# Regrouping the tokens of the channel projections: five groups of 400, 384, 384, 384 and 512 in place of 16 and four of 512

## The edit

The first group now has the 16 meta tokens and the first 384 others, three groups have 384 and the last has 512. The extra units that held all 16-token parts in one bank are gone; each half's x projection has 30 units in place of 25, the LRU's 40 in place of 36, each one group wide. `GRP_END` is the last tile of each group, and `XAT` places two units of a group behind each of its last tile and the two tiles after. `FILL` and `TRS` are redrawn for the new counts. The evacuations follow the same groups (cut here: the branches for the 16-token units go). The LRU's gate units keep their four pieces of 512.

```diff
--- before.py
+++ after.py
@@ -17,7 +17,8 @@
 EPS = 1e-6
 KB = 1024
 C_Z, C_X, C_B, C_C, C_DT, C_LG, C_LX = 0, 1024, 2048, 2304, 2560, 2576, 3600
-GRP = [(0, 16)] + [(16 + 512 * j, 512) for j in range(4)]
+GRP = [(0, 400), (400, 384), (784, 384), (1168, 384), (1552, 512)]
+GRP_END = [3, 6, 9, 12, 16]
 
 
 def toff(i):
@@ -336,16 +337,16 @@
         s_out = [sem("out_stored%d" % i) for i in range(2)]
 
 
-        XU = [(ct, gi) for gi in range(1, 5) for ct in range(6)] + [None]
+        XU = [(ct, gi) for gi in range(5) for ct in range(6)]
         NX = len(XU)
 
 
 
         XAT = [[] for _ in range(17)]
-        for gi in range(1, 4):
+        for gi in range(4):
             for j in range(6):
-                XAT[4 * gi + 1 + (0, 0, 1, 2, 2, 3)[j]].append((gi - 1) * 6 + j)
-        XAT[16].extend(range(18, NX))
+                XAT[GRP_END[gi] + j // 2].append(gi * 6 + j)
+        XAT[16].extend(range(24, NX))
 
         def uT_count(tiles):
 
@@ -358,11 +359,8 @@
 
 
 
-        X1U = [None] + [(ct, gi) for gi in range(1, 5) for ct in range(6)]
-        LXU = []
-        for s in range(4):
-            LXU.append((s, None, 0))
-            LXU.extend((s, cc, gi) for cc in (2 * s, 2 * s + 1) for gi in range(1, 5))
+        X1U = [(ct, gi) for gi in range(5) for ct in range(6)]
+        LXU = [(cc // 2, cc, gi) for cc in range(8) for gi in range(5)]
         N1, NL = len(X1U), len(LXU)
 
         def spread(sizes):
@@ -372,14 +370,14 @@
                 m += a + b
             return lists
 
-        FILL = [spread([(1, 1)] + [(1 if k in (2, 4, 6, 8, 10, 12, 14, 15) else 0, 1) for k in range(1, 16)]),
-                spread([(2, 1) if k % 4 == 0 else (1, 1) for k in range(16)])]
+        FILL = [spread([(1, 1) if k < 14 else (0, 1) for k in range(16)]),
+                spread([(2, 1) if k % 2 == 0 else (1, 1) for k in range(16)])]
         assert FILL[0][15][1][-1] == N1 - 1 and FILL[1][15][1][-1] == NL - 1
 
 
 
         CT_ORDER = (4, 5, 0, 1, 2, 3)
-        TRS = [(), (16, 15, 14, 13), (12, 11, 10, 9), (), (8, 7, 0, 1, 6, 5, 2, 3, 4)]
+        TRS = [(), (16, 15, 14, 13), (12, 11, 10), (9, 8, 7), (6, 5, 0, 1, 4, 2, 3)]
         TR_ORDER = [c for cl in TRS for c in cl]
         CONV = [[], []]
         zleft = list(range(1, 17))
@@ -613,7 +611,7 @@
                     if g == 1 and k in (5, 9, 13):
 
                         use = 3 + (5, 9, 13).index(k)
-                        pool.wait_ge(s_lxmm, 9 * (use - 2))
+                        pool.wait_ge(s_lxmm, 10 * (use - 2))
                         load_lru(use)
                     if g == 1 and k == 14:
 
@@ -674,22 +672,18 @@
 
             def x_unit(u):
                 bk = 1 + u % 4
-                if XU[u]:
-                    ct, gi = XU[u]
-                    units = [(ct, 0) + GRP[gi]]
-                    if ct < 4:
-                        pe.wait_ge(s_wx[ct // 2], 16)
-                    else:
-                        pe.wait_ge(s_wbc, 16)
-                    pe.wait_ge(s_uT, uT_count(4 * gi + 1)[0])
-                    pe.wait_ge(s_uTd, uT_count(4 * gi + 1)[1])
+                ct, gi = XU[u]
+                o, n = GRP[gi]
+                if ct < 4:
+                    pe.wait_ge(s_wx[ct // 2], 16)
                 else:
-                    units = [(ct, ct * 16, 0, 16) for ct in range(6)]
+                    pe.wait_ge(s_wbc, 16)
+                pe.wait_ge(s_uT, uT_count(GRP_END[gi] + 1)[0])
+                pe.wait_ge(s_uTd, uT_count(GRP_END[gi] + 1)[1])
                 if u >= 4:
                     pe.wait_ge(s_pre, u - 3)
-                for ct, col, o, n in units:
-                    for kc in range(8):
-                        mm = pe.matmul(P[bk][:, col:col + n], lhsT=xbc_weights(0, ct, kc), rhs=uT[:, kc, o:o + n], start=kc == 0, stop=kc == 7)
+                for kc in range(8):
+                    mm = pe.matmul(P[bk][:, 0:n], lhsT=xbc_weights(0, ct, kc), rhs=uT[:, kc, o:o + n], start=kc == 0, stop=kc == 7)
                 mm.then_inc(s_xmm, 1)
 
             def z_unit(g, i, bk):
@@ -762,13 +756,10 @@
                 if m == 0:
                     for k in range(2):
                         pe.wait_ge(s_wx[k], 32)
-                    units = [(ct, ct * 16, 0, 16) for ct in range(6)]
-                else:
-                    ct, gi = X1U[m]
-                    units = [(ct, 0) + GRP[gi]]
-                for ct, col, o, n in units:
-                    for kc in range(8):
-                        mm = pe.matmul(P[bk][:, col:col + n], lhsT=xbc_weights(1, ct, kc), rhs=uT[:, kc, o:o + n], start=kc == 0, stop=kc == 7)
+                ct, gi = X1U[m]
+                o, n = GRP[gi]
+                for kc in range(8):
+                    mm = pe.matmul(P[bk][:, 0:n], lhsT=xbc_weights(1, ct, kc), rhs=uT[:, kc, o:o + n], start=kc == 0, stop=kc == 7)
                 mm.then_inc(s_x1mm, 1)
 
             def fill_second(m):
@@ -778,14 +769,10 @@
                 if m >= 2:
                     pe.wait_ge(s_xpd if m % 2 else s_xpa, m // 2)
                 pe.wait_ge(s_wl[s % 3], 16 * (s // 3 + 1))
-                if cc is None:
-                    units = [(j, j * 16, 0, 16) for j in range(2)]
-                else:
-                    units = [(cc % 2, 0) + GRP[gi]]
-                for j, col, o, n in units:
-                    for kc in range(8):
-                        mm = pe.matmul(P[bk][:, col:col + n], lhsT=wsc[s % 3][:, kc, j * 128:(j + 1) * 128], rhs=uT[:, kc, o:o + n],
-                                       start=kc == 0, stop=kc == 7)
+                j, (o, n) = cc % 2, GRP[gi]
+                for kc in range(8):
+                    mm = pe.matmul(P[bk][:, 0:n], lhsT=wsc[s % 3][:, kc, j * 128:(j + 1) * 128], rhs=uT[:, kc, o:o + n],
+                                   start=kc == 0, stop=kc == 7)
                 mm.then_inc(s_lxmm, 1)
 
             def conv_unit(g, e):
@@ -809,7 +796,7 @@
             def conv_transposes(g, c):
 
                 n, o, t = tn(c), toff(c), TR_ORDER.index(c)
-                gi = (c + 3) // 4
+                gi = max(0, (c - 1) // 3) if c < 16 else 4
                 pe.wait_ge(s_cv, 30 * g + (4 - gi) * 6 + 6)
                 if t >= 2:
                     pe.wait_ge(s_xb, 17 * g + t - 1)
@@ -968,7 +955,7 @@
                             pe.wait_ge(s_gate, m - 3)
                     else:
                         pe.wait_ge(s_xr, 2 * cc + 2)
-                    o, n = GRP[j + 1]
+                    o, n = 16 + 512 * j, 512
                     for kc in range(8):
                         mm = pe.matmul(P[bk][:, 0:n], lhsT=wsc[w_slot(use)][:, kc, (cc % 2) * 128:(cc % 2 + 1) * 128], rhs=uT[:, kc, o:o + n],
                                        start=kc == 0, stop=kc == 7)
...
@@ -1607,7 +1581,7 @@
 
             def gate_gelu(cc, j):
 
-                o = GRP[j + 1][0] - 16
+                o = 512 * j
                 act.wait_ge(s_gmm, 4 * cc + j + 1)
                 act.activation(out=yT_lru[:, cc, o:o + 512], in_=P[(6, 7, 0, 1)[j]][:, :], func=AF.Gelu_apprx_tanh).then_inc(s_gate, 1)
```

More of the change, by code:

```diff
@@ L1129, in pre_unit @@
                 dve.wait_ge(s_xmm, u + 1)
[L1130 to L1135, removed]
+                ct, gi = XU[u]
+                o, n = GRP[gi]
+                dve.tensor_copy(out=pre[:, ct, 3 + o: 3 + o + n], in_=P[1 + u % 4][:, 0:n]).then_inc(s_pre, 1)
             dve.wait_ge(s_nw1, 16)
@@ L1247, in fill_copy @@
                     dve.wait_ge(s_lxmm, m + 1)
[L1248 to L1252, removed]
+                    o, n = GRP[gi]
+                    dve.tensor_copy(out=xpre[:, cc, 3 + o: 3 + o + n], in_=P[7][:, 0:n]).then_inc(s_xpd, 1)
             def lru_constants(k):
@@ L1578, in fill_copy @@
                     act.wait_ge(s_x1mm, m + 1)
[L1579 to L1584, removed]
+                    ct, gi = X1U[m]
+                    o, n = GRP[gi]
+                    act.activation(out=pre[:, ct, 3 + o: 3 + o + n], in_=P[6][:, 0:n], func=AF.Copy).then_inc(s_p1a, 1)
                 else:
@@ L1587, in fill_copy @@
                     act.wait_ge(s_lxmm, m + 1)
[L1588 to L1593, removed]
+                    o, n = GRP[gi]
+                    act.activation(out=xpre[:, cc, 3 + o: 3 + o + n], in_=P[6][:, 0:n], func=AF.Copy).then_inc(s_xpa, 1)
             def lru_tanh(k):
```

## What the kernel has to compute

```python
h = jnp.concatenate([meta, x], axis=1)                       # 2064 tokens
u = rmsnorm(h, norm1_w[li]); proj = u @ w_in[li]
z, xbc, dt_raw, g_lru, x_lru = jnp.split(proj, IN_SPLITS, axis=-1)
# ssd_mixer
xbc = jax.nn.silu(causal_dwconv(xbc, conv_w, conv_b))
# ... chunked recurrence over chunks of 128 tokens, gated by silu(z), rmsnorm per group
# rglru_mixer
xr = causal_dwconv(xr, conv_w, conv_b)
# ... gates, associative scan, gelu(gate), rmsnorm
h = h + jnp.concatenate([y_ssd, y_lru], axis=-1) @ w_out[li]
u = rmsnorm(h, norm2_w[li])
h = h + (jax.nn.silu(u @ w_gate[li]) * (u @ w_up[li])) @ w_down[li]
```

## The kernel as it stood

| | us |
|---|---|
| median of 3 runs | 1178.14 (1175.5 to 1364.95) |
| the profiled execution's own time | 1178.85 |
| its span (slowest core; the eight lie between 1167.4 and 1177.2) | 1177.2 |
| TensorE matmuls busy | 1102.3 (94%) |
| VectorE, ScalarE, GpSimd busy | 573.2, 499.2, 271.5 |

### One profiled run, no edit

One profiled execution on the slowest core, in us unless ns is written; L12 is line 12 of the kernel. 1 busy time (PEld: TensorE's weight loads), 2 busy tenths in 40 slices (PEclk: granted clock), 3 DMA queues, 4 the chain that ended last, 5 costly groups with the idle time before them and its releaser, 6 DMA issues.

```text
span 1177.2 us, 19061 instructions; the slowest of 8 cores (1167.4 to 1177.2 us)
## 1 busy us (share of the span) xinstructions
PE 1102.3 (94%) x6354; PEld 534.7 (45%) x6354; DVE 573.2 (49%) x780; ACT 499.2 (42%) x899; POOL 271.5 (23%) x265
## 2 busy tenths in 40 slices
PE   1899989999899998989999999999999999999997
PEld 1455455544455553434445554444444444444443
DVE  3653258730378836767665563333333333334444
ACT  4526656654466639898813352111111111113443
POOL 6900058820377741333220000000000000000000
PEclk9999989999899989999999999999999999999999
DMA  9742200000402253110385009103500090001112
GB/s 189 167 80 37 37 1 2 2 1 1 57 4 35 33 164 56 18 19 0 126 207 107 1 1 146 35 0 41 95 1 1 7 155 1 1 1 54 72 72 89
DMA packets 41660, 62.22 MB, mean 53 GB/s; under 512 B 5456, under 2 KB 31056, under 8 KB 41568
## 3 DMA queue, kind: packets, MB, share of 16 engines
q0 software_dynamic: 29920, 28.87, 17.0%
q1 hardware_dynamic: 11648, 32.14, 8.5%
HBM read 81.49 MB, written 8.39 MB: 76 GB/s over the span
## 4 chain that ended last, share of the span: by engine, by line
PE 87%; DVE 4%; DMA 3%; issue 3%; ACT 2%; DVEq 0%; SPq 0%; ACTq 0%; POOLq 0%
PE P L1090 13%; PE P L1096 13%; PE P L1112 12%; PE P L1003 5%; PE P L995 5%; PE P L787 5%; PE P L699 4%; PE P L973 4%; PE P L771 4%; PE P L806 4%; PE P L692 3%; DMA arena<-w_in 3%; PE P L942 3%; PE P L951 2%; PE P L956 2%
## 5 line engine op out<-in xcount | busy, mean ns | idle before, releaser
L1710 ACT ACTIVATE arena<-P 128x512 f32<-128x512 f32 x88 | 52.6, 597 | 341.0 <-PE P L1090 340.9
L1448 DVE TENSOR_TENSOR arena<-arena,P 128x512 bf16<-128x512 f32 x88 | 60.5, 688 | 238.4 <-PE P L1096 227.4
L1090 PE MATMUL P<-arena 128*128 128x512 bf16 x704 | 166.3, 379 | 0.5 <-DVE arena L1416 0.5
L1096 PE MATMUL P<-arena 128*128 128x512 bf16 x704 | 166.3, 379 | 0.0
L1112 PE MATMUL P<-arena 128*128 128x512 bf16 x704 | 158.0, 378 | 3.9 <-DVE arena L1456 2.9
L1456 DVE TENSOR_TENSOR arena<-arena,P 128x512 f32<-128x512 f32 x128 | 87.6, 687 | 56.5 <-PE P L1112 56.1
L1112 PEld LDWEIGHTS P<-arena 128*128 128x128 bf16 x704 | 64.6, 97 | 94.7 <-issue 29.3
L1096 PEld LDWEIGHTS P<-arena 128*128 128x128 bf16 x704 | 68.9, 98 | 83.1
L1090 PEld LDWEIGHTS P<-arena 128*128 128x128 bf16 x704 | 68.7, 98 | 83.0 <-issue 0.6
L1467 ACT ACTIVATE arena<-arena 128x1024 bf16<-128x1024 f32 (+1 forms) x49 | 51.7, 1056 | 91.8 <-DVE arena L1416 56.5
L659 POOL DMA_DIRECT2D arena<-w_gate x4 | 3.7, 914 | 331.2 <-PE P L1112 222.2
(11 more groups left out here) (194 smaller groups left out, 1717.5 us busy)
## 6 DMA issues: line engine op xcount, KB each, us to landing
arena<-x SPq DMA_DIRECT2D x32, 512.0 KB, 6.8
out<-arena SPq DMA_DIRECT2D x16, 512.0 KB, 2.6
arena<-w_in POOLq DMA_DIRECT2D x12, 512.0 KB, 5.9
arena<-w_out SPq DMA_DIRECT2D x8, 512.0 KB, 6.5
arena<-w_in POOLq DMA_DIRECT2D x3, 1024.0 KB, 15.0
arena<-w_gate POOLq DMA_DIRECT2D x2, 1536.0 KB, 15.4
arena<-w_up POOLq DMA_DIRECT2D x2, 1536.0 KB, 23.9
arena<-w_down POOLq DMA_DIRECT2D x2, 1536.0 KB, 31.0
```

The source lines that it names most:

```text
L1090: mm = pe.matmul(P[bg][:, :], lhsT=wgs[sl][:, kc, f * 128:(f + 1) * 128], rhs=u2T[:, kc, tg * 512:(tg + 1) * 512], start=kc == 0, stop=kc ...
L1096: mm = pe.matmul(P[bu][:, :], lhsT=wus[sl][:, kc, f * 128:(f + 1) * 128], rhs=u2T[:, kc, tg * 512:(tg + 1) * 512], start=kc == 0, stop=kc ...
L1448: dve.tensor_tensor(out=hb[:, f, :], in0=sgb[step % 2], in1=P[2 + step % 2][:, :], op=ALU.mult).then_inc(s_hf, 1)
L1710: act.activation(out=sgb[step % 2], in_=P[step % 2][:, :], func=AF.Silu).then_inc(s_sg, 1)
```

## Expected

TensorE was taken to bound the kernel from the B/C weights' landing to the second recurrence's end; +6 - 5 - 3 - 3.3, about -5, with about -1.5 for the clock, gave 1171.5 us, range 1162 to 1181.

## Timing with the edit

New time over old: 1.0046, so close to no change.

The kernel became slower: 1180.47 us (median of 9 runs) against 1175.5 us, a ratio of 1.0046 with an interval of 1.0033 to 1.0059. The forecast was 1171.5 us.

A forecast was written before the change was run, and what follows sets the result against it.

The forecast's parts named there:

- a loss of 6 us in the first projection: First x projection: net +5 us from new gaps and slipped transposes against earlier weights, and perhaps +1 for the clock.
- gains of 12.8 us behind it: Stages after the first projection: -5 us in convolutions, -3 and -3.3 in fills of the loops, about -1.5 from the clock.
- 7.4 us of gaps behind the wait for the B/C weights: First projection: groups wait for copies of tiles 6, 9, 12 and 16 (about 1.25, 2.2, 1.25, 2.7 us).
- weights 3.5 us earlier, two transposes that slip behind them: First projection: held-back x loads land weights an estimated 3.5 us before 44.5 us; two transposes slip, costing 1.2 us.
- one microsecond for the clock in this projection: First projection: perhaps +1 us for the clock, on top of net +5 us.
- The forecast's way to slower, 1182 us: First projection: half clock after each new gap and weights no earlier, some 10 us more.
- 5 us from the convolutions: Convolutions: no sixteen-column units (2.1 us) or 1.2 us ScalarE waits, two fewer transposes ending each half; together -5 us.
- 6.3 us from the two recurrence loops: Recurrence loops: -3 us from fills ahead of the first half's normalised transposes, -3.3 us from dropping sixteen-column fills in both.
- 1.5 us from a clock that stays up behind shorter tails: Whole kernel: shorter tails may keep the clock up, about -1.5 us.

## Afterwards

### Why the prediction was wrong

**The main cause of the loss** is the first x projection, interleaved with the normalisation: it ended at 91.0 us in place of 82.1 (mean of the eight cores). With this projection alone in its old groups and places the kernel took 1171.96 us, a ratio of 0.9976 to the kernel before (0.9958 to 0.9994), against 1180.47 us for the whole change. Within it the main part is that each group of units starts right behind the transpose of its own last tile and so waits for that tile's copy out of PSUM: with the starts moved one tile later, at the same group sizes, the projection ended at 84.2 us and the kernel took 1176.5 us.

**The balance of the forecast.** It set a loss of 6 us in the first projection against gains of 12.8 us behind it (5 from the convolutions, 6.3 from the two recurrence loops, 1.5 from the clock). The projection lost 8.9 us, and the stages up to the end of the second loop gained 4.8. So the forecast had the right cause of loss, a little too small; its direction failed by the gains that did not come, those of the loops above all.

**Forecast: 7.4 us of gaps behind the wait for the B/C weights.** Right: 1.48, 2.26, 1.48 and 3.14 us on the slowest core, 8.4 us. The mean of the eight cores is 8.4 us too, where the kernel before has 0.4 us of idle time behind that wait.

**Forecast: weights 3.5 us earlier, two transposes that slip behind them.** Right for the landing: 36.6 us in place of 40.2 (means), and TensorE went on behind it at 37.1 us in place of 40.7. All eight cores waited for these weights, 0.7 to 5.0 us; in the kernel before five did, 1.7 to 3.2 us. (On two cores in each kernel the trace puts this wait down to a VectorE instruction that the unit does not need; TensorE went on 0.4 to 0.5 us behind the landing there too.) The two transposes cost 0.9 us (0.45 each) in place of 1.2. What the forecast left out is other work that now stands behind the wait: the four units ahead of it hold 400 columns each in place of 512. At 1.73 us for 8 matmuls of 512 columns that is 1.5 us, an estimate.

**Forecast: one microsecond for the clock in this projection.** Too small. From TensorE's start behind the weights to the projection's end it took 53.9 us in place of 41.4, 12.5 us more; the gaps make 8.0 of them, the transposes 0.9, the columns 1.5, and the remaining 2 us are about what matmuls at half pace cost, an estimate. The granted clock was at its lower level for 8.5 us of this stage in place of 0.9. In the changed kernel it was low behind the wait for the weights on six of the eight cores, behind the gap of 2.26 us on three, behind the last gap, broken by one transpose, on six, and behind the two gaps of 1.48 us on none. Behind that last gap the 48 matmuls of 512 columns took 13.24 us on the slowest core, and 10.52 us on a core of the run where that gap was gone. The forecast's way to slower, 1182 us, had half clock behind every gap and weights that land no earlier; neither came, so that its time lies near the measured one is luck.

**Forecast: 5 us from the convolutions.** They gave 2.6 us (1.5 and 1.1). The sixteen-column units went as forecast, but the transposes were not just cut from nine to seven at the end: there are now three sets of them in the middle in place of two, and each set waits for VectorE's copies. On one core TensorE waited 2.4 us for such copies in the first half before and 2.5 us after. The forecast counted the set that shrank and not the one that was added.

**Forecast: 6.3 us from the two recurrence loops.** This is the largest miss: they gave 1.2 us, 2.5 in the first and a loss of 1.3 in the second. The forecast took the steps as bound by TensorE's work once a fill (a unit of a later projection, put into a step to keep TensorE busy) stands ahead of the normalised transposes. That wait did fall, from 10.1 to 8.1 us on the slowest core. But a fill of 384 columns runs 1.30 us in place of 1.73 for 512, and it has to cover a second chain: from the segment matmuls over ScalarE's exponential and VectorE's weights to the first matmul of the next step. It falls short by 0.36 us in the step that was followed, on core 4. There the matmul behind the fill (the scores) and the first matmul of the next step start 0.06 us apart in most steps of the kernel before, and 0.19 us at most. In the changed kernel they start 0.23 to 0.49 us apart in 19 of the 20 steps with a fill of 384 or 400 columns behind the segments, and 0.06 to 0.14 us in the ten steps with one of 512. What is over 0.06 us adds up to 3.2 to 3.4 us in the first loop and 1.9 to 2.2 in the second on the eight cores (at most 0.3 in either loop before), which is about what the forecast lacks.

In the first loop steps with two fills of 512 columns took 5.96 us before; with two of 384 they should have taken 5.10 (5.96 less twice 0.43) and took 5.38 to 5.53. With more fills behind the segments in the second loop this gap went (at most 0.1 us in all) and most steps with three fills fell from about 6.75 to 6.46 us, while two of them grew by 1.7 and 0.6 us, where TensorE waits for the normalisation of the step's output; the kernel took 1179.6 us in place of 1180.5. So a step has two places that need cover, and cutting the fills finer uncovered one while it covered the other. A loop with full cover in both places was not tried.

**Forecast: 1.5 us from a clock that stays up behind shorter tails.** Right in direction. From the end of the first projection to the end of the second loop the granted clock was low for 6.4 us in place of 16.7 (means). Step sizes and z took 36.7 us in place of 37.7, and the loops reached the first matmul of their first step after 6.1 us in place of 7.3 and 7.7 in place of 8.2: 2.7 of the 4.8 us gained, at most, since in the loops the fills of that stretch changed too. The microsecond in step sizes and z was not forecast there and is luck: with the first projection alone as before, the low clock and the 37.7 us came back.

The gap in the steps hardly shows as idle time, because the matmul before it is recorded as 0.22 us long where its pace is 0.06. The Trainium skill, Perfetto Trace Analysis, in its section Identifying the Most-Contended Engine, says that matmul busy share is no good measure of how close a kernel is to its roofline. This trace agrees: of the 0.36 us only 0.20 is listed as idle.

### What to carry to other kernels

When work is cut into other groups, go through each consumer's first wait: a group that begins right behind the step that completes its input pays the whole handover, and one more independent step in between hides it. Filler work is sized by the chain it covers, so cutting it finer can uncover a chain that the larger piece hid, although the sum of work falls. When a wait ends earlier, count the work that the change moves behind it before crediting the difference.

### What was not expected of the hardware

In the kernel before, 16 matmuls of 512 columns at 31.65 us took 5.00 us, where 16 at full pace take 3.6, while the granted clock of that stretch is shown as 1.00. The row of the timeline, two rows of its weight loads, and the stretch from 20 to 40 us (us, then busy time of each engine, granted clock, DMA share, GB/s):

```profile
31.65 5.00 PE L692 MATMUL P<-arena 128*128 128x512 bf16 x16
...
34.21 0.15 PEld L692 LDWEIGHTS P<-arena 128*128 128x128 bf16 x1 [0.28 <-issue]
...
34.55 1.61 PEld L692 LDWEIGHTS P<-arena 128*128 128x128 bf16 x8 [0.19 <-issue]
```

```profile
20.00:40.00 20.00, 10.06 (x59) 5.43 (x60) 9.97 (x9) 9.70 (x23) 19.55 (x30) 1.00 1.13 237
```

The weight loads stand alone, 0.43 us apart, up to 34.21 us and run on end from 34.55 us. The first record of the granted clock in this core's trace begins at 34.45 us, just there. So the 1.00 ahead of it is no reading, and early in a trace the pace of the matmuls tells more than the clock that is shown.

The same gap did not always lower the clock: the one of about 2.26 us at the third group was followed by 4.44 us for 16 matmuls of 384 columns on the slowest core, and by 2.76 us on core 4.
